# Weights laid by the host as unbroken blocks in loading order, in an eight-core decoder layer

## The edit

The host lays the weights out in the order in which the kernel loads them, and the kernel reads blocks without gaps. `ffn1_w_out` is left as it was, and so are the sums, the slots, the waits and the order of the loads. Rows become 4 KB for `pw` and the up part of `W0`, 2 KB for the two halves of its gate part, 8 KB for every piece ("in", "dn" and the mixer's) and for `raw_c`, 512 B for `w_rank`. An "in" piece and a `raw_c` block are now one DMA of 1 MB instead of two of 512 KB, so their semaphores count 16 where they counted 32.

```diff
 def piece_landed(p):
-    return sum(32 if PIECES[q][0] == "in" else 16 for q in range(p + 1) if PIECE_SLOT[q] == PIECE_SLOT[p])
+    return 16 * sum(1 for q in range(p + 1) if PIECE_SLOT[q] == PIECE_SLOT[p])
...
-            def gate_raw(par, wv, j):
-                sp.dma_start(pw[:, par, 0, :, :], wv[:, :, ds(j * P, P)]).then_inc(gate_full[par], 16)
+            def gate_raw(par, j):
+                sp.dma_start(pw[:, par, 0, :, :].rearrange("p k n -> p (k n)"), w1_c[j, 0, :, :]).then_inc(gate_full[par], 16)
...
             def load_c(k):
-                for a, col in enumerate((C_UA, C_UB)):
-                    sp.dma_start(raw_c[k][:, :, a * P:(a + 1) * P], wmv[:, :, col + k * P:col + (k + 1) * P]).then_inc(c_full[k % 4], 16)
+                sp.dma_start(raw_c[k][:, :, :].rearrange("p k n -> p (k n)"), conv_c[k, :, :]).then_inc(c_full[k % 4], 16)
...
-                if name == "in":
-                    for a in range(2):
-                        sp.dma_start(w[:, :, a * DV:(a + 1) * DV],
-                                     w2v[:, ks, a * DFF + i * DV:a * DFF + (i + 1) * DV]).then_inc(done, 16)
-                elif name == "dn":
-                    sp.dma_start(w[:, :, :], o2v[:, 2 * half:2 * half + 2, :]).then_inc(done, 16)
-                else:
...
-                    sp.dma_start(w[:, :, :], src[:, ks, col + 512 * i:col + 512 * (i + 1)]).then_inc(done, 16)
+                sp.dma_start(raw[PIECE_SLOT[p]][:, :], pieces_c[p, :, :]).then_inc(piece_full[PIECE_SLOT[p]], 16)
...
-                        sp.dma_start(w_rank[:, :, :], wmv[:, :, C_LR:C_LR + RANK]).then_inc(rank_in, 16)
+                        sp.dma_start(w_rank[:, :, :].rearrange("p k n -> p (k n)"), rank_c).then_inc(rank_in, 16)
...
-            sp.dma_start(W0[:, 0, 0:4, :], w1v[:, 0:4, 0:P]).then_inc(w0_in, 16)
+            sp.dma_start(W0[:, 0, 0:4, :].rearrange("p k n -> p (k n)"), w1_c[0, 0, :, 0:4 * P]).then_inc(w0_in, 16)
...
-                pe.wait_ge(c_full[k % 4], 32 * (k // 4 + 1))
+                pe.wait_ge(c_full[k % 4], 16 * (k // 4 + 1))
...
+def piece_layout(inputs):
...
+    for name, i, half in PIECES:
+        ks = slice(4 * half, 4 * half + 4)
+        if name == "in":
+            w = np.concatenate([into[:, ks, col + i * DV:col + (i + 1) * DV] for col in (0, DFF)], axis=2)
+        elif name == "dn":
+            w = down[:, 2 * half:2 * half + 2, :]
+        else:
+            src, col = sources[name]
+            w = src[:, ks, col + 512 * i:col + 512 * (i + 1)]
+        laid.append(w.reshape(P, 4 * 512))
```

More of the change, by code:

```diff
@@ L15 @@
 import concourse.bass as bass
+import numpy as np
 from concourse import mybir
@@ L262, in xt_part, with build @@
     return next(i for i, (a, b) in enumerate(XT_PARTS[half]) if a <= k < b)
-def build(nc, x, ffn1_w_in, ffn1_w_out, ffn1_post_g, w_mix_in, gla_w_gate_up, gla_b_gate, gla_w_proj, conv_w_proj,
-          w_mix_out, mix_post_g, ffn2_w_in, ffn2_w_out, ffn2_post_g, xt_c_in, cols_c, taps_c, ident_c, masks_c,
-          tri_c, out):
+def build(nc, x, ffn1_w_out, ffn1_post_g, gla_w_gate_up, gla_b_gate, mix_post_g, ffn2_post_g, w1_c, pieces_c, conv_c, rank_c,
+          xt_c_in, cols_c, taps_c, ident_c, masks_c, tri_c, out):
     F32, FR, U8 = mybir.dt.float32, mybir.dt.float32r, mybir.dt.uint8
@@ L275, in ktiles @@
         return w[0, :, :].rearrange("(k p) n -> p k n", p=P)
-    w1v, w2v, wmv = ktiles(ffn1_w_in), ktiles(ffn2_w_in), ktiles(w_mix_in)
-    wgv, wcv = ktiles(gla_w_proj), ktiles(conv_w_proj)
-    o1v, o2v, omv = ktiles(ffn1_w_out), ktiles(ffn2_w_out), ktiles(w_mix_out)
+    o1v = ktiles(ffn1_w_out)
     xv = x[0, :, :].rearrange("(t p) n -> p t n", p=P)
@@ L547, in load_xt, with up_raw, pair_raw @@
                              xt_c_in[half, a:b, :, :].rearrange("k p t -> p k t")).then_inc(xt_in[half][part], 16)
-            def gate_raw(par, wv, j):
-                sp.dma_start(pw[:, par, 0, :, :], wv[:, :, ds(j * P, P)]).then_inc(gate_full[par], 16)
-            def up_raw(par, wv, j):
-                sp.dma_start(pw[:, par, 1, :, :], wv[:, :, ds(DFF + j * P, P)]).then_inc(up_full[par], 16)
-            def pair_raw(j, par, wv):
+            def gate_raw(par, j):
+                sp.dma_start(pw[:, par, 0, :, :].rearrange("p k n -> p (k n)"), w1_c[j, 0, :, :]).then_inc(gate_full[par], 16)
+            def up_raw(par, j):
+                sp.dma_start(pw[:, par, 1, :, :].rearrange("p k n -> p (k n)"), w1_c[j, 1, :, :]).then_inc(up_full[par], 16)
+            def pair_raw(j, par):
                 if j == 2:
@@ L563, in pair_raw @@
                     sp.wait_ge(form_lo, forms_done(j - 2, "A22"))
-                gate_raw(par, wv, j)
-                up_raw(par, wv, j)
+                gate_raw(par, j)
+                up_raw(par, j)
             def store_even(m, src):
@@ L588, in store_sums, with hidden_phase @@
                              s_buf[:, :, :].rearrange("p f t -> p (f t)")).then_inc(s_stored, 16)
-            def hidden_phase(wv, ov):
-                pair_raw(3, 1, wv)
+            def hidden_phase(ov):
+                pair_raw(3, 1)
                 store_even(0, E[:, 1, :])
@@ L596, in hidden_phase @@
                 for i in range(1, NM - 1):
-                    pair_raw(2 * i + 2, 0, wv)
+                    pair_raw(2 * i + 2, 0)
                     store_even(i, hid[:, 0, 1, :])
-                    pair_raw(2 * i + 3, 1, wv)
+                    pair_raw(2 * i + 3, 1)
                     store_odd(i)
@@ L640, in load_c @@
             def load_c(k):
-                for a, col in enumerate((C_UA, C_UB)):
-                    sp.dma_start(raw_c[k][:, :, a * P:(a + 1) * P], wmv[:, :, col + k * P:col + (k + 1) * P]).then_inc(c_full[k % 4], 16)
+                sp.dma_start(raw_c[k][:, :, :].rearrange("p k n -> p (k n)"), conv_c[k, :, :]).then_inc(c_full[k % 4], 16)
             def load_piece(p):
                 name, i, half = PIECES[p]
-                w, done = view(raw, p), piece_full[PIECE_SLOT[p]]
-                ks = slice(4 * half, 4 * half + 4)
                 if name == "v" and i == 1:
@@ L663, in load_piece @@
                     sp.wait_ge(conv_act, KT)
-                if name == "in":
-                    for a in range(2):
-                        sp.dma_start(w[:, :, a * DV:(a + 1) * DV],
-                                     w2v[:, ks, a * DFF + i * DV:a * DFF + (i + 1) * DV]).then_inc(done, 16)
-                elif name == "dn":
-                    sp.dma_start(w[:, :, :], o2v[:, 2 * half:2 * half + 2, :]).then_inc(done, 16)
-                else:
-                    src, col = {"k": (wmv, C_K), "q": (wmv, C_Q), "v": (wmv, C_V), "og": (wmv, C_OG), "ga": (wmv, C_GA),
-                                "gb": (wmv, C_GB), "gp": (wgv, 0), "cp": (wcv, 0), "mo": (omv, 0)}[name]
-                    sp.dma_start(w[:, :, :], src[:, ks, col + 512 * i:col + 512 * (i + 1)]).then_inc(done, 16)
+                sp.dma_start(raw[PIECE_SLOT[p]][:, :], pieces_c[p, :, :]).then_inc(piece_full[PIECE_SLOT[p]], 16)
             def out_phase(ov):
@@ L707, in _ @@
             sp.dma_start(cols[:, 0:VROWS], cols_c).then_inc(cols_in, 16)
-            sp.dma_start(W0[:, 0, 0:4, :], w1v[:, 0:4, 0:P]).then_inc(w0_in, 16)
+            sp.dma_start(W0[:, 0, 0:4, :].rearrange("p k n -> p (k n)"), w1_c[0, 0, :, 0:4 * P]).then_inc(w0_in, 16)
             load_xt(0, 0)
             load_xt(0, 1)
-            sp.dma_start(W0[:, 0, 4:8, :], w1v[:, 4:8, 0:P]).then_inc(gate_full[0], 16)
+            sp.dma_start(W0[:, 0, 4:8, :].rearrange("p k n -> p (k n)"), w1_c[0, 0, :, 4 * P:]).then_inc(gate_full[0], 16)
             load_xt(0, 2)
             load_xt(0, 3)
-            sp.dma_start(W0[:, 1, :, :], w1v[:, :, ds(DFF, P)]).then_inc(up_full[0], 16)
+            sp.dma_start(W0[:, 1, :, :].rearrange("p k n -> p (k n)"), w1_c[0, 1, :, :]).then_inc(up_full[0], 16)
             load_xt(0, 4)
@@ L718, in _ @@
                 load_xt(1, part)
-            gate_raw(1, w1v, 1)
-            up_raw(1, w1v, 1)
-            pair_raw(2, 0, w1v)
+            gate_raw(1, 1)
+            up_raw(1, 1)
+            pair_raw(2, 0)
             sp.dma_start(cw[:, :], taps_c).then_inc(taps_in, 16)
-            hidden_phase(w1v, o1v)
+            hidden_phase(o1v)
             out_phase(o1v)
@@ L2810, in _, with row_tiles, conv_layout @@
             halves_rstd(29, HEADS + 4, 4.0 * EPS, 4, 2)
-INPUTS = ["ffn1_w_in", "ffn1_w_out", "ffn1_post_g", "w_mix_in", "gla_w_gate_up", "gla_b_gate", "gla_w_proj", "conv_w_proj",
-          "w_mix_out", "mix_post_g", "ffn2_w_in", "ffn2_w_out", "ffn2_post_g"]
+INPUTS = ["ffn1_w_out", "ffn1_post_g", "gla_w_gate_up", "gla_b_gate", "mix_post_g", "ffn2_post_g"]
 COLUMNS = ((V_FFN1, "ffn1_pre_g"), (V_MIX, "mix_pre_g"), (V_FFN2, "ffn2_pre_g"), (V_CB, "conv_dw_b"),
            (V_LG, "conv_ln_g"), (V_LB, "conv_ln_b"), (V_GN, "gla_norm_g"))
+def row_tiles(w):
+    return np.asarray(w)[0].reshape(-1, P, w.shape[-1]).transpose(1, 0, 2)
+def piece_layout(inputs):
```

(20 more changed lines are left out.)

## The computation

```
x = x + 1/2 * rms(swiglu(rms(x) @ ffn1_w_in) @ ffn1_w_out)      # D_FF = 2816, w_in is 1024 x 5632
z = rms(x) @ w_mix_in                                            # q|k|v|low rank|output gate|conv a,b|gates
y_gla  = W_gla  (rms_head(gated_linear_attention(q,k,v,alpha)) * silu(g))
y_conv = W_conv silu(layer_norm(depthwise_conv31(ua * sigmoid(ub))))
x = x + rms(W_out (sigmoid(gate_a) * y_gla + sigmoid(gate_b) * y_conv))
x = x + 1/2 * rms(swiglu(rms(x) @ ffn2_w_in) @ ffn2_w_out)       # same shapes as the first
```

## Where the time went without the edit

| | |
|---|---|
| median of 3 runs | 1054.51 us (1052.54, 1054.51, 1095.17) |
| the profiled execution | 1057.24 us; span of its slowest core 1054.8 us, so 2.4 us lie around the span |
| spans of the cores | 1040.4 to 1054.8 us |
| TensorE busy, slowest core | 1007.0 us, 95% of the span |
| VectorE, ScalarE, GpSimd busy | 73%, 47%, 25% |
| DMA packets of one core | 138604, 172.67 MB; under 2 KB 91312 |
| HBM read by one core | 151.15 MB |

### Profiler output for the unedited kernel

How to read it: one execution, slowest core, us unless ns; L and a number is a source line. 1 busy time by engine, 2 the same in 40 slices (tenths; PEclk the granted TensorE clock), 3 DMA queues, 4 the chain that set the end, 5 groups by cost and what they waited for, 6 DMA issues and landing times. The chain is left out here.

```text
span 1054.8 us, 12594 instructions; the slowest of 8 cores (1040.4 to 1054.8 us)
## 1 busy us (share of the span) xinstructions
PE 1007.0 (95%) x4592; PEld 822.4 (78%) x4592; DVE 773.1 (73%) x1076; ACT 500.1 (47%) x687; POOL 259.8 (25%) x203
## 2 busy tenths in 40 slices
PE   6999999999999999988999999999999999988897
PEld 2688888888888888867888777798798898766676
DVE  5998766666566475476676679657879989986776
ACT  4543333332332333233443377456588347865574
POOL 0607545544544544100000065200000004010000
PEclk9999999999999999999999999999999999989999
DMA  8313542533534342677468789612372069999994
GB/s 242 86 70 90 134 114 73 130 100 85 115 103 108 90 120 90 172 235 210 131 179 255 187 262 249 184 41 80 120 214 106 1 200 323 290 290 273 294 338 165
DMA packets 138604, 172.67 MB, mean 164 GB/s; under 512 B 6960, under 2 KB 91312, under 8 KB 137136
## 3 DMA queue, kind: packets, MB, share of 16 engines
q1 hardware_dynamic: 138544, 171.88, 56.7%
HBM read 151.15 MB, written 20.71 MB: 163 GB/s over the span
## 5 line engine op out<-in xcount | busy, mean ns | idle before, releaser
L2298 DVE TENSOR_TENSOR w_lo<-raw,w_hi 128x2048 fp32r<-128x2048 f32 (+1 forms) x64 | 142.6, 2253 | 15.4 <-ACT w_hi L1537 15.2
L2673 POOL TENSOR_TENSOR ws<-pw,ws 128x512 fp32r<-128x512 f32 x80 | 118.6, 1485 | 114.9 <-ACT ws L1365 84.9
L1537 ACT ACTIVATE w_hi<-raw 128x2048 fp32r<-128x2048 f32 (+1 forms) x64 | 119.6, 1889 | 55.9 <-DMA raw<-in_ffn_w_in 26.7
L2673 POOL TENSOR_TENSOR ws<-s_sum,ws 128x512 fp32r<-128x512 f32 x59 | 77.0, 1313 | 84.3 <-ACT ws L1365 84.3
L1522 ACT ACTIVATE f_h<-f_raw 128x1024 fp32r<-128x1024 f32 x55 | 58.2, 1059 | 79.9 <-DMA f_raw<-in_ffn_w_out 38.6
L1365 ACT ACTIVATE ws<-s_sum 128x512 fp32r<-128x512 f32 x60 | 36.6, 629 | 122.9 <-DVE s_sum L1885 72.1
L1365 ACT ACTIVATE ws<-pw 128x512 fp32r<-128x512 f32 x84 | 52.5, 628 | 79.3 <-PE PU L790 77.5
L2009 DVE TENSOR_TENSOR f_l<-f_raw,f_h 128x1024 fp32r<-128x1024 f32 x55 | 68.1, 1246 | 29.0 <-ACT f_h L1522 28.9
L1908 DVE TENSOR_TENSOR u<-PU,u 128x512 f32<-128x512 f32 x40 | 27.6, 691 | 73.1 <-PE PU L790 73.0
L889 PE MATMUL PU<-f_h 128*128 128x512 f32 x176 | 71.3, 405 | 8.7 <-DVE f_l L2009 8.7
L890 PE MATMUL PU<-f_l,f_h 128*128 128x512 f32 x176 | 70.5, 401 | 0.0
(11 more groups left out here) (442 smaller groups left out, 2800.4 us busy)
## 6 DMA issues: line engine op xcount, KB each, us to landing
raw<-in_ffn_w_in SPq DMA_DIRECT2D x44, 512.0 KB, 10.4
pw<-in_ffn_w_in SPq DMA_DIRECT2D x42, 512.0 KB, 8.9
raw<-in_w_mix_in SPq DMA_DIRECT2D x20, 1024.0 KB, 6.7
f_raw<-f_d SPq DMA_DIRECT2D x77, 256.0 KB, 3.8
f_raw<-in_ffn_w_out SPq DMA_DIRECT2D x66, 256.0 KB, 5.8
f_d<-s_buf SPq DMA_DIRECT2D x11, 1024.0 KB, 7.3
raw<-in_ffn_w_out SPq DMA_DIRECT2D x11, 1024.0 KB, 15.4
raw_c<-in_w_mix_in SPq DMA_DIRECT2D x16, 512.0 KB, 8.4
```

Source lines behind the costliest of these rows:

```text
L1537: A(w_hi[PIECE_SLOT[p]][:, c], raw[PIECE_SLOT[p]][:, c], ACT.Copy).then_inc(piece_hi, 1)
L2298: TT_(w_lo[s][:, c], raw[s][:, c], w_hi[s][:, c], ALU.subtract).then_inc(piece_lo, 1)
L2673: PT(ws[:, i, 1, :, :], form_source(name, par), ws[:, i, 0, :, :], ALU.subtract).then_inc(form_lo, 1)
```

## Timing with the edit

The changed kernel takes 1044.34 us (median of four executions), the kernel before 1056.96 us in the same measurement.

A forecast was written before the change was run, and what follows sets the result against it. The second FFN's loads bound the kernel. Core 4's terms, 0.5 + 0.7 + 1.0 + 10.3, give 12.5 us, but core 1, held at 0.81, gains 4.8, so the slowest span falls by 5.3: median 1049 us, range 1037 to 1057.

The forecast's parts named there:

- The choice of the slowest core: Core 1, held at 0.81 in the second FFN, sets the end; the slowest span falls by 5.3 us.
- No late core is held: Rival: no late core has a held clock, so core 4's sum of 12.5 us counts: 1042 us; chance 0.30.
- the forecast's sum for a core at full clock: Core 4, whole span: 0.5 + 0.7 + 1.0 + 10.3 = 12.5 us less, a span of 1042.3 us.
- Rows set the rate: Saturated loads: longer rows raise the rate; 8 KB packets run at 335 to 355 GB/s, 345 taken.
- The second FFN, -10.3: Second FFN, core 4: faster loads remove TensorE's 10.3 us of waits for `hidden`; TensorE becomes the bound; bounds 0 and -10.7.
- SP's waits for free slots: Sign in the changed profile: SP waits for slots from 940 us on.
- nothing there waits for a slot: Second FFN before the change: in one column block's chain from DMA landing to TensorE's transposes, nothing waits for a slot.
- The opening, -1.0: Opening of the second FFN: VectorE's 1.38 us wait for the high part of `in(0, 1)` goes; -1.0 us, bounds 0 and -1.4.
- the queue run 4 us ahead: Mixer: its last twelve pieces take 36.5 us instead of 40.5, so the second FFN's first pieces land up to 4 us earlier.
- The start, -0.5: Start of the kernel: `W0` loads faster in longer rows, shortening TensorE's waits for `XT`; -0.5 us, bounds 0 and -0.7.
- the end of the first FFN, -0.7: `load_c(0)`, queued ahead of the last two `f_raw` loads, takes 3.0 us instead of 3.8; -0.7 us, bounds 0 and -1.5.

The follow-up runs named there:

- the unbroken blocks cut to 1 KB: The changed kernel with each "in" piece still one unbroken 1 MB block and one DMA, but in rows of 1 KB: 0.9958 to before, median 1054.2 us.
- the moved transfers: The changed kernel with the masks and conv blocks 0 and 1 moved back in SP's order in the first FFN: 0.978 to before, median 1037.7 us.
- the 88 matmuls: One of three products left out of the second FFN's input products: 1.0016 from the kernel before; 0.9819, median 1041.6 us, from the changed kernel.
- all but in: The changed kernel with the 22 "in" pieces left at 1 KB rows and two DMAs: 0.9964 to before, median 1056.6 us.

## Looking back

### Why the prediction was right or wrong

**The choice of the slowest core failed.** The forecast, 1049 us, rested on a core held at 0.81 in the second FFN, as core 1 was in the profiled execution of before. Its rival *No late core is held*, with a chance of 0.30, gave 1042 us, and that is what came: 1044.34 us, a fall of 12.6 against the rival's 12.5. That the sizes agree so closely is luck: with more executions, beside the experiments, the two kernels lie 18.9 us apart (1060.5 and 1041.6), and the mean span of the eight cores falls by 17.5 us between the two profiled executions (1048.8 to 1031.3). So the forecast's sum for a core at full clock, 12.5 us, was too small. How wrong the choice of the core was, the same runs tell. In the 37 executions of the kernel before that remain, one shows cores as low as 0.975 and 0.979, one 0.981 and 0.982, and no other a core under 0.983; in the changed kernel's eight it is never under 0.988. So the hold is no regular property of the kernel: I gave 0.42 to what a single execution showed. What sets it is not known. In before, core 1 fell after a stretch in which TensorE had idled:

```profile
930.00:940.00 10.00, 5.98 (x22) 4.30 (x22) 6.97 (x14) 6.26 (x16) 3.12 (x5) 0.83 1.01 299
...
950.00:960.00 10.00, 10.00 (x41) 8.35 (x40) 5.68 (x5) 4.46 (x4) 0.00 (x0) 0.81 1.00 267
```

But that gap before the residual step is on every core, and core 4 was back at 1.00 by 960 us.

**Rows set the rate: right.** 8 KB packets ran at 335 GB/s on core 5, at the lower edge of the 335 to 355 that I named (330 to 345 on the eight cores over the interval of `hidden`), and shorter rows in the same blocks lost the gain step by step.

**The second FFN, -10.3: the mechanism right, the size a little small, and the bound it passes to half wrong.** The interval of `hidden` fell by 11.0 us between the two slowest cores, and from 73.0 to 60.9 on the mean of the eight cores. From the end of `x` to the end of the span it is 115.5 us on core 4 and 104.2 on core 5, on the mean of the eight cores 116.3 and 103.4. Of the 11.0 us, 9.7 are TensorE's idle time, the waits that I had counted; the rest is shorter busy time for the same 282 matmuls (63.15 us on core 4, 61.87 on core 5, both at a clock of 1.00), and why is not shown.

SP's waits for free slots, which the forecast named as a sign, are 70.8 us from 940 to 1030 us on core 5. They were 24.8 us on core 4 of before, so "nothing there waits for a slot" holds for the one column block that was followed and not for the stage. And the stage did not pass to TensorE: it came to stand on both at once. The sum itself needed 333 GB/s and I took 345, so a margin of 4% was all that it had; I should have called this a tie.

**The opening, -1.0: the size right on two cores, the reason not borne out.** TensorE's wait for `x` went from 3.9 us (core 4) to 2.6 (core 5); on the mean of the eight cores it went from 3.1 to 2.6. VectorE reaches the residual step on core 5 without the wait for the high part of `in(0, 1)` that core 4 had the earlier trace rows:

```profile
923.20 6.68 DVE L2284 TENSOR_TENSOR w_lo<-raw,w_hi 128x2048 fp32r<-128x2048 f32 x3
929.80 1.28 DVE L2604 TENSOR_TENSOR m_g<-PG,post_row 128x512 f32<-128x512 f32 x2
931.14 1.41 DVE L2609 SCALAR_TENSOR_TENSOR x<-m_g,stat,FACC 128x512 f32<-128x512 f32 x2
```

I had put this down to the mixer's 8 KB rows letting the queue run 4 us ahead. But from 880 to 910 us the mixer's pieces came at 304 GB/s in 8 KB packets (core 5) where they had come at 319 in 2 KB packets (core 4). What holds the rate there to 300 or so was not tried. The rows of "in" itself fit better. With 1 KB rows for "in", 21 of 32 cores in four profiles have the wait, and it is longest, 3.85 us, where the mixer's rows are 8 KB (the unbroken blocks cut to 1 KB). With longer rows for "in", 13 of 48 cores in six profiles have it, 1.25 us at most.

**The start, -0.5, and the end of the first FFN, -0.7: not resolved on single cores.** XT's waits are 7.7 us on core 5 for 9.2 on core 4, but 9.0 on core 6 in the next profile of the same kernel. ScalarE's wait for `f_raw`, 5.65 us before, is 3.42 us in one profile of the changed kernel and 5.35 in the other. The order in the queue counts for more here than the rows of `load_c(0)`, as the moved transfers show. Taken over many profiles the start does show: the first of the 55 steps `f_l` (the rows at the end of this text) begins, on the mean of the eight cores, at 441.8 to 442.3 us in three profiles with the old rows ahead of it and at 441.1 to 441.6 in eight with the new ones in the same order, some 0.8 us earlier.

**What stays open.** Beside the experiments the kernel before took 1060.5 us and the changed one 1041.6 (0.9837), a larger gain than in the first measurement (0.988); the two intervals overlap by a hair. A part of it lies ahead of the second FFN: `x` ends, on the mean of the eight cores, at 932.5 to 933.9 us in the three profiles with the old rows ahead of it and at 927.9 to 932.7 in the eight with the new ones, some 2.8 us earlier, 0.8 of them at the start. Which loads bring the other 2 us is not shown.

### What to carry to other kernels

Where loads saturate the transfer engines and an engine waits for them, lay the weights out on the host so that each partition's part is one long row: 1 KB to 4 KB brought most of it here, and unbroken order alone brought nothing. Before forecasting which engine takes over, work out how far its own time lies below the loads'; if it is within a few per cent, expect a tie, and expect that relieving either side alone gives nothing. Don't build the forecast on a clock that one profiled execution shows on two of eight cores; look at other executions' clocks, or give it the chance of an accident.

### What the runs showed of the hardware beyond that

**The clock was lower where TensorE had less to do.** Over the interval of `hidden` the eight cores of the kernel before without the 88 matmuls show a granted clock of 0.84 to 0.93; with "all but in", which has the same loads there and all matmuls, they show 0.95 to 1.00. In the changed kernel they show 1.00, without the 88 matmuls 0.95 to 1.00. The kernel before without them, core 1:

```profile
960.00:1000.00 40.00, 26.43 (x94) 19.20 (x93) 27.89 (x21) 23.98 (x21) 0.00 (x0) 0.83 0.96 284
```

That is 0.28 us for a matmul, where core 4 of before, at 1.00 in the same stretch, has 0.22 (32.33 us for 145). So part of the work that was saved came back as slower matmuls. It is one profiled execution of each kernel, and the held core 1 of before shows that a low clock also comes with a busy TensorE (0.81 with 76.91 of 80 us busy).

**One core of a pair falls behind in the first FFN.** In all four pairs of both profiled executions the core that began the output phase later, by its own time, ended it later still, by 4 to 7 us (in three of four pairs of the changed kernel's next profile). Each core's times count from its own first instruction, so which of the two was ahead on a common clock is not shown. Steps of that phase on VectorE (first and last start), the changed kernel, cores 0 and 1:

```profile
L1995 DVE TENSOR_TENSOR f_l<-f_raw,f_h x55: 1209/1220/2733, 440.4 to 651.8; 128x1024 fp32r<-128x1024 f32 x55
...
L1995 DVE TENSOR_TENSOR f_l<-f_raw,f_h x55: 1208/1218/2732, 442.6 to 657.3; 128x1024 fp32r<-128x1024 f32 x55
```

2.2 us at its start became 5.5 at its end, and of their spans' difference, 6.6 us, this is the larger part. It fits two cores drawing on one memory, but no run took one core of a pair away. The Trainium skill (HBM Reference, Specifications (TRN2)) gives a pair 716 GB/s, some 358 for each core when both load. The 328 to 345 GB/s that the cores of the changed kernel move over the interval of `hidden` in its two profiles agree, and by that figure longer rows have little more to win.
